# A weight stream in rows of 16 KB, two blocks to a transfer

## The diff under test

The host interleaves the blocks by twos, so that row p of pair m holds row p of block 2m and then row p of block 2m+1: 16 KB. The ring is still ten slots in the same 80 KB of a partition, as five double slots. One transfer (2 MB) fills a double slot and one semaphore tells of both blocks; it is issued when both blocks that were in the double slot have been used. TensorE still reports each block as used by itself. Blocks 0 to 73 come so, as 37 pairs. The last two blocks come alone: block 74 whole, out of the first half of the last pair's rows, and block 75 in four pieces of 2 KB a row. Computation and its order are the same.

```diff
+PAIRS = BLOCKS // 2 - 1
...
-        ring = [sb(f"ring{s}", BLOCK) for s in range(RING)]
+        pairs = [sb(f"pair{s}", 2 * BLOCK) for s in range(RING // 2)]
+        ring = [pairs[s // 2][:, (s % 2) * BLOCK:(s % 2 + 1) * BLOCK] for s in range(RING)]
...
-        raw_in = [sem(f"raw_in{s}") for s in range(RING)]
+        raw_in = [sem(f"raw_in{s}") for s in range(RING // 2)]
+        alone_in = [sem("alone_in0"), sem("alone_in1")]
...
-                for n in range(first, first + count):
-                    if n >= RING:
-                        old = n - RING
-                        if old in KEY_BLOCKS:
-                            sp.wait_ge(chunks_split, 4 * (KEY_BLOCKS.index(old) + 1))
-                        else:
-                            sp.wait_ge(block_used, used_count(old))
-                    whole = HALF if n == BLOCKS - 1 else BLOCK
-                    sp.dma_start(ring[n % RING][:, 0:whole], stream[n][:, 0:whole]).then_inc(raw_in[n % RING], 16)
-                    for kk in range(1, BLOCK // whole):
-                        c = slice(kk * whole, (kk + 1) * whole)
-                        sp.dma_start(ring[n % RING][:, c], stream[n][:, c]).then_inc(tail_in[kk], 16)
+                for m in range(first // 2, (first + count) // 2):
+                    if m >= RING // 2:
+                        for old in (2 * m - RING, 2 * m + 1 - RING):
+                            if old in KEY_BLOCKS:
+                                sp.wait_ge(chunks_split, 4 * (KEY_BLOCKS.index(old) + 1))
+                            else:
+                                sp.wait_ge(block_used, used_count(old))
+                    if m < PAIRS:
+                        sp.dma_start(pairs[m % (RING // 2)][:, :], stream[m][:, :]).then_inc(raw_in[m % (RING // 2)], 16)
+                        continue
+                    sp.dma_start(ring[2 * m % RING], stream[m][:, 0:BLOCK]).then_inc(alone_in[0], 16)
+                    for kk in range(BLOCK // HALF):
+                        c = kk * HALF
+                        sp.dma_start(ring[(2 * m + 1) % RING][:, c:c + HALF], stream[m][:, BLOCK + c:BLOCK + c + HALF])\
+                            .then_inc(tail_in[kk] if kk else alone_in[1], 16)
...
             def block_in(n):
-                pe.wait_ge(raw_in[n % RING], 16 * (n // RING + 1))
+                if n < 2 * PAIRS:
+                    pe.wait_ge(raw_in[n % RING // 2], 16 * (n // RING + 1))
+                else:
+                    pe.wait_ge(alone_in[n - 2 * PAIRS], 16)
                 return ring[n % RING]
...
-                act.wait_ge(raw_in[n % RING], 16 * (n // RING + 1))
+                act.wait_ge(raw_in[n % RING // 2], 16 * (n // RING + 1))
...
-    return np.ascontiguousarray(np.concatenate([blocks_of(parts[s]) for s in STAGES]))
+    blocks = np.concatenate([blocks_of(parts[s]) for s in STAGES])
+    return np.ascontiguousarray(blocks.reshape(BLOCKS // 2, 2, P, BLOCK).transpose(0, 2, 1, 3).reshape(-1, P, 2 * BLOCK))
```

## What the kernel has to compute

```python
def reference(x, mem, ...):
    mem_n = rms_norm(mem, mem_norm_g)
    h = rms_norm(x, norm1_g)
    q_r, k_r, v_r, g_r, p_in, q_m, gates = split(h @ w_in)        # 1024 x 7168
    o_ret  = retention_branch(q_r, k_r, v_r, g_r, ...) @ w_ret_o  # 1024 x 1024
    o_pool = pool_branch(p_in, ...) @ w_pool_o                    # 512 x 1024
    o_mem  = memory_branch(q_m, mem_n @ w_mem_kv, ...) @ w_mem_o  # 1024 x 1024, 512 x 1024
    merged = sigmoid(gate_r) * o_ret + sigmoid(gate_p) * o_pool + sigmoid(gate_m) * o_mem
    x = x + merged @ w_out                                        # 1024 x 1024
    h = rms_norm(x, norm2_g)
    x = x + square(relu(h @ w_ff1)) @ w_ff2                       # 1024 x 4096, 4096 x 1024
    return rms_norm(x, final_norm_g)
```

## Baseline

| | |
|---|---|
| time, median of 3 runs | 270.58 us (269.34 to 272.37) |
| profiled execution: time, span of its slowest core | 270.26 us, 268.4 us |
| spans of the 8 cores | 261.7 to 268.4 us |
| PE busy | 218.0 us (81% of the span) |
| VectorE, ScalarE, GpSimd busy | 74.0, 58.5, 12.4 us |
| DMA | 83.95 MB in 13096 packets, mean 313 GB/s |
| the SyncE queue's packets, share of 16 engines | 94.2% |
| chain that ended last: PE, DMA | 58%, 37% |

### One profiled run, no edit

The page is one execution under the profiler, slowest core; times in us unless marked ns, Lnnn a source line. Parts: engine busy times, 40 slices in busy tenths (PEclk is TensorE's granted clock), DMA queues, the critical chain, the costliest instruction groups (busy, mean ns, idle before and its releaser), DMA issues.

```text
span 268.4 us, 3396 instructions; the slowest of 8 cores (261.7 to 268.4 us)
## 1 busy us (share of the span) xinstructions
PE 218.0 (81%) x1174; PEld 120.4 (45%) x1174; DVE 74.0 (28%) x150; ACT 58.5 (22%) x97; POOL 12.4 (5%) x23
## 2 busy tenths in 40 slices
PE   0749999999999999999999978867766665566573
PEld 0638885325699333798856322322222121121252
DVE  0475877934444310222540122010101010000112
ACT  2565527607534232101000011000000003000001
POOL 2101006201000000000100000000000000000000
PEclk9979888889889989999999999999999999999998
DMA  6999999999999999999999999999999999999911
GB/s 144 283 292 364 308 331 336 335 342 332 335 336 338 331 338 328 330 337 328 341 337 329 335 331 338 337 325 336 341 337 337 311 353 337 338 330 335 307 70 42
DMA packets 13096, 83.95 MB, mean 313 GB/s; under 512 B 1604, under 2 KB 1942, under 8 KB 3480
## 3 DMA queue, kind: packets, MB, share of 16 engines
q1 hardware_dynamic: 12792, 83.59, 94.2%
q10 hardware_dynamic: 288, 0.15, 0.2%
HBM read 83.47 MB, written 0.26 MB: 312 GB/s over the span
## 4 chain that ended last, share of the span: by engine, by line
PE 58%; DMA 37%; DVE 2%; issue 1%; SPq 1%; ACT 1%; DVEq 0%; ACTq 0%
DMA ring<-in_stream 37%; PE bank L351 25%; PE bank L372 7%; PE bank L373 7%; PE bank L374 7%; PE bank L405 4%; PE bank L461 3%; PE bank L625 1%; PE bank L450 1%; PE bank L360 1%; SPq L298 1%; PE bank L417 1%; PE bank L517 0%; PE bank L471 0%; DVE sig_r L1069 0%
## 5 line engine op out<-in xcount | busy, mean ns | idle before, releaser
L351 PE MATMUL bank<-ring,h2T 128*64 128x512 f32 x128 | 30.6, 600 | 13.8 <-DMA ring<-in_stream 13.2
L351 PE MATMUL bank<-ring,h_near 128*64 128x512 f32 x160 | 39.5, 656 | 0.0
L351 PE MATMUL bank<-ring,hidT 128*64 128x512 f32 x96 | 23.2, 601 | 14.3 <-DMA ring<-in_stream 14.3
L351 PEld LDWEIGHTS bank<-ring,h_near 128*64 128x64 f32 x160 | 12.3, 149 | 25.1 <-issue 25.0
L351 PEld LDWEIGHTS bank<-ring,h2T 128*64 128x64 f32 x128 | 9.3, 136 | 31.6 <-issue 31.6
L351 PEld LDWEIGHTS bank<-ring,hidT 128*64 128x64 f32 x96 | 6.9, 136 | 30.1 <-issue 30.1
L372 PE MATMUL bank<-hr_hi,wk_hi 128*128 128x512 f32 x32 | 14.1, 439 | 3.9 <-DVE wk_lo L841 3.9
L1093 DVE TENSOR_SCALAR relu<-bank 128x512 f32<-128x512 f32 x4 | 2.8, 692 | 44.2 <-PE bank L351 44.2
L841 DVE SCALAR_TENSOR_TENSOR wk_lo<-ring,params,wk_hi 128x512 fp32r<-128x512 f32 x16 | 11.5, 750 | 8.9 <-ACT wk_hi L669 8.5
L669 ACT ACTIVATE wk_hi<-ring,params 128x512 fp32r<-128x512 f32 x16 | 11.2, 721 | 12.2 <-PE bank L374 9.4
L374 PE MATMUL bank<-hr_hi,wk_lo 128*128 128x512 f32 x32 | 13.8, 431 | 0.0
(11 more groups left out here) (183 smaller groups left out, 304.5 us busy)
## 6 DMA issues: line engine op xcount, KB each, us to landing
ring<-in_stream SPq DMA_DIRECT2D x75, 1024.0 KB, 22.6
x_nat<-in_x_rot SPq DMA_DIRECT2D x4, 512.0 KB, 8.4
mem_nat<-in_mem SPq DMA_DIRECT2D x2, 512.0 KB, 27.7
ring<-in_stream SPq DMA_DIRECT2D x4, 256.0 KB, 26.3
grp<-in_grp SPq DMA_DIRECT2D x1, 256.0 KB, 25.5
cos<-in_cos_table SPq DMA_DIRECT2D x1, 128.0 KB, 14.8
sin<-in_sin_table SPq DMA_DIRECT2D x1, 128.0 KB, 15.9
out<-y SPq DMA_DIRECT2D x1, 128.0 KB, 1.8
```

The costliest lines, as they stand in the source:

```text
L351: last = pe.matmul(dst[half * TOK:(half + 1) * TOK, :], lhs(k), w[:, c:c + HALF], start=k == 0, stop=k == 2 * count - 1)
```

## On the chip

New time over old: 1.0064, so slower.

The changed kernel took 271.05 us (median of 20 runs, 268.10 to 273.33), the kernel before in the same comparison 268.60 us (20 runs, 266.59 to 272.37). The ratio is 1.0064, 95% interval 1.0037 to 1.0090: slower by 0.6%, about 1.7 us. A program on all 8 cores has a faster and a slower state, and the ratio is that of runs in the faster one alone, not of the two medians, which lie 2.45 us apart. The prediction was 267.6 us, faster.

What follows compares the result with a forecast made beforehand. The prediction took the weight stream to bound the kernel: 270.6 us less about 3 us from a better rate, with nothing for start, reload or tail, gives 267.6 us, 8 in 10 between 259 and 273 us.

Steps and rivals of the forecast that it cites:

- the gain in rate: In the weight stream: rows of 16 KB raise the DMA rate; a fifth of some 13 us is taken, about 3 us.
- The tail is the same: At the kernel's end: the last two blocks still come alone, so nothing changes there.
- a cost per packet: In the weight stream: about 45 ns for each packet, so 16 KB rows would reach 355 GB/s, 6% more.
- two stretches with a low rate: Stretches with rows of 4 KB or less under way: 261 and 302 GB/s, against 336 GB/s in rows of 8 KB.
- The doubt that the prediction itself gave: On the steady rate: the memory that all cores read may limit it, whatever the row; most of 13 us isn't there.
- The late start: At the start: the first pair lands about 3 us later than block 0 did, so keys start later; no cost at the end.
- The engines should not run dry: In the weight stream: of 12.3 us queued ahead some 6 remain after later start and reload, so DMA never idles.
- its way to the other side: Near 120 to 140 us: uneven DMA engines empty a shortened queue, 4 us lost, 274.5 us; slower by over 1%: 0.18.

## Looking back

### Why the prediction was wrong

**The main cause of the measured outcome, as far as the runs show one, is the end of the kernel.** The 37th pair carries blocks 72 and 73, so TensorE gets block 72 only when block 73 is in, and then has four blocks to do without another wait. From the landing of block 73 to the last matmul the cores took 7.7 us on average, 6.6 us before: 1.1 us, half of it TensorE's lower clock in the last matmuls. Two runs change this end alone. With only block 72 made to wait for block 73 in the old kernel, it slowed by 1.2% (0.6 to 1.8%). With the last four blocks alone in the new one, cores at full clock (a mean of 0.93 or more) finished at 261.0 us, against 262.3 us for the change and 260.3 us for the old kernel. So the end makes 1.3 of 2.0 us there, with a standard error of about 0.5 us. The rest has no cause that was shown, and how the 1.7 us of the main comparison divide is an estimate from these runs.

Between the forecast, 3 us faster, and the result, 1.7 us slower, lie 4.7 us. Two steps of the prediction failed: the gain in rate, which is the 3 us, and the end, which turned no change into a loss.

**"The tail is the same" failed.** The prediction put the end at nothing, since the last two blocks still come alone. It looked at which transfers come alone, and not at how much work stands behind the last wait. Before, block 74's landing ended the last wait, with 3.67 us of matmuls behind it; after, block 73's did, with 7.13 us at full clock. Blocks 74 and 75 were in before TensorE got to them, so it mattered nothing that they came alone. The rows showed it: the last wait ended at 259.51 us, which the prediction took for the landing of the last block, and two blocks of work stood behind it. Counted from block 73's landing, the end is 2.85 + 3.67 = 6.5 us before and 7.13 us after. The further loss is the clock, which the prediction didn't have either.

**The gain in rate, 3 us, was mis-sized: none shows.** The estimate made a cost per packet, 45 ns, out of two stretches with a low rate, 261 and 302 GB/s, and took a fifth of what follows from it. The packets fell from 13096 to 7768, and the rate from 20 to 140 us stayed at 333 GB/s, the mean of eight cores; with the pairs in rows of 8 KB, cores took 261.5 us at full clock against 262.3 us in rows of 16 KB. Both low stretches lie in the first 34 us, and the changed kernel has such a one too, 269 GB/s from 16 to 20 us. The doubt that the prediction itself gave, that what limits the steady rate isn't the packets, was right and should have had the whole weight. The Trainium skill ("HBM Reference", Specifications) gives about 358 GB/s to each of two cores that share a memory, and the 327 to 337 GB/s of the cores here over 20 to 140 us, whatever the row, fit such a limit better than one of the packets; no run here had a core alone.

**The late start costs nothing at the end: right at full clock.** The first key matmul came 4 us later (22.0 against 18.0 us), and with the first pair split the full-clock cores gained nothing (262.9 against 262.3 us), as the stream ran on.

**"The engines should not run dry" held in the profiled run, but only at a clock near full.** The loads issued from 120 to 140 us took 16.3 us or more to land, and the DMA share over 20 to 140 us was 0.99 or 1.00 on all cores. On cores that got a clock of 0.81 from 60 to 160 us, in the experiments, the engines did run dry: 12.8 us of that stretch lost with double slots, 7.4 us with single ones, and spans 7 us over the old kernel's (274.3 against 267.4 us). The prediction named running dry near 120 to 140 us as its way to the other side, and put it at 274.5 us. Of the 7 us, the end is about 1.5 us, the late start 1.6 us, and the rest, some 4 us, is put down to the reload by twos: with the first pair split, so without the late start, double slots still lost 10.8 and 11.8 us of the stream on two such cores, single slots 6.2 to 9.0 us on six. Whether a little of this is in the measured 0.6% stays open. In the main comparison only one run of the changed kernel was traced, and it had none of it; but in 5 of its 14 runs that count in the ratio the slowest core had a mean clock of 0.89 to 0.91.

### What to carry to other kernels

- Behind a saturated stream the time from the last landing to the end is what counts. Count the work behind the last wait that TensorE really has, not the transfers that come alone: coarser transfers just ahead of the small ones undo them.
- A ring of as many bytes in half as many slots is reloaded later, by up to one block. That showed no cost while the producer was the bottleneck, and cost some 4 us where the consumer had a slow stretch: look at the shortest time from issue to landing, and at what it would be on a core with the lower clock.
- Once DMA is at 1.00 on every core, a longer row has to be shown to raise the rate before anything is built on it. Compare stretches in the steady state, not at the start.

### What the runs showed of the hardware

- TensorE's clock fell in some of the bursts of matmuls at the end. Where it had been idle for 4.2 to 5.3 us ahead of the last four blocks, these took 8.81 to 9.95 us on all eight cores; with waits of 0.3 to 3.3 us ahead, 7.13 us on five of eight cores and 8.48 to 8.81 us on three (7.13 us behind the longest of these waits, 8.81 us behind one of 2.79 us). The same edit of one wait so cost 2.3 us, more than the 1.83 us of matmuls that it held back. The Trainium skill ("TensorE: Matmul & The Clock Gate", HAM oscillation — how this bites in real kernels) describes this, waits for DMA between short bursts of matmuls that send the clock to its lower level again and again. The traces of the last stage agree: behind the pairs' waits of up to 3 us, bursts of 16 matmuls took 3.65 us or, with the clock lower, up to 5.35 us, where behind the single blocks' waits, mostly of 1 to 2 us, nearly every burst of 8 took 1.94 us.
- A clock of 0.81 that lasted 100 us and more was granted alike to two neighbouring cores: in one run of the changed kernel cores 4 and 5 had 0.863 and 0.856 and spans of 273.8 and 274.2 us, the other six 0.945 to 0.956 and 261.1 to 263.7 us. That is 11 us between cores that do the same work, many times the effect in question, and it was read off only by comparing cores at like clock.
- Cutting the number of packets from 13096 to 7768 changed neither the rate from 20 to 140 us (333 GB/s, the mean of eight cores) nor the busy share of the DMA engines (94.2 and 94.4% for the stream's queue).
